# A decoder block in eight cores: split reduced-precision products replaced by plain float32 products

## The chip, the cores and the metric

One Trainium2 chip runs the kernel on its 8 cores. Each core takes 128 of the 1024 tokens, with the 128 tokens before them for the attention window and the convolution, and no core talks to another. Every core reads the whole set of weights, 66 chunks of 1 MB. The metric is the device time in microseconds (us) of the slowest core.

The engines are named as the profile names them: PE (TensorE, matrix products), PEld (its loading of the stationary operand), DVE (VectorE), ACT (ScalarE), POOL (GpSimd) and SP (SyncE, which issues the weight loads).

## The reference, cut to what matters

```python
h = rmsnorm(x, norm1_g)
q, k, v, conv_in, gate_logits = split(h @ w_in)
y_attn = sliding_window_sink_attention(rope(rmsnorm(q)), rope(rmsnorm(k)), v, sinks) @ w_attn_out
glu = a * sigmoid(gt)                              # a, gt = halves of conv_in, 1024 channels each
y = causal_depthwise_conv(glu, conv_w, 31 taps) + conv_b
y_conv = silu(layernorm(y)) @ w_conv_out
x = x + (sigmoid(g_a) * y_attn + sigmoid(g_b) * y_conv) @ w_out
x = x + square(relu(rmsnorm(x) @ w_up)) @ w_down   # 1024 -> 4096 -> 1024
```

Everything is float32, D_MODEL is 1024, with 16 query heads and 4 key/value heads of 64.

## The kernel before

The order of the work is a list of 66 weight chunks, each 128 x 2048 float32 (L57 to L62): six `conv` chunks, two `kv`, four `q`, two more `conv`, eight `gate`, four each of `attn_out`, `conv_out` and `out`, sixteen `up` and sixteen `down`. Each engine has its own hand-written program that walks through this list. PE does chunk i. ACT and DVE do, in step j, what hangs on chunk j - 1 of the list. Small tables say in which step a filler task runs.

SP loads the chunks in order into nine landing buffers `w_raw`, and each load waits until the chunk nine places earlier has been used (semaphore `s_used`).

The eight `conv` chunks are multiplied as they land, in float32: 16 products of 128 x 128 by 128 x 158 each (L405). The trace shows two matmul records for each such product. The other 58 chunks are split. ACT writes a rounded copy `w_hi` in the type float32r (L652, `split_high`), and either POOL (L346, 35 chunks) or DVE (L920, 23 chunks, `DVE_LOW`) writes the rest, `w_lo` = `w_raw` - `w_hi`. The activations are split in the same way (`h_hi` and `h_lo`, `o_`, `c_`, `m_`, `hn_`, `a_`). A product is then the sum of three: activation high by weight high, activation low by weight high, and activation high by weight low (`token_chunk`, L364 and L369; `down`, L521). Such a chunk is 12 products of 128 x 512, with one record each; a `kv` chunk, which is wanted for two blocks of tokens, is 24.

The depthwise convolution has 31 taps over 8 groups of 128 channels. Tap 0 is ACT's (L695). The other 30 taps of three pairs of groups are fused multiply-adds on DVE (L979, 180 instructions), placed by `DVE_TAPS`. For the first pair ACT makes the products (L713) and POOL adds them (L339).

Between the chunks PE does transposes, attention scores (L439) and the mixing of values (L468). It waits there for DVE and ACT: for the head norms (`norm_k`, `norm_q`), the masked scores (`mask_scores`, L1035 to L1040), the layer norm of the convolution (`y_total`, `y_centre`, `square_total`, `layer_norm`), `merge_attention` and `merge_conv`, and the squared ReLU (`relu`, `hidden`).

Of the kernel before, what the change touches and what calls it, by code (L numbers as in the profile page):

```python
# [23 lines left out]
P = 128  # L24
# [37 lines left out]
SLOTS, HI_SLOTS = 9, 5  # L62
# [3 lines left out]
LEAD = 4  # L66
DVE_LEAD = 2
SPLIT_STEP = {6: 4, 7: 5, 8: 5, 9: 6, 10: 7, 17: 14, 18: 15, 26: 21, 27: 22, 28: 23, 32: 29}

WARM_UP = 17  # L70

SPLIT = [i for i, (kind, n) in enumerate(ORDER) if kind != "conv"]
DVE_LOW = [7, 10, 24, 28, 30, 32, 34, 37, 39, 41, 43, 45, 47, 49, 51, 53, 55, 57, 59, 60, 61, 63, 65]
POOL_LOW = [i for i in SPLIT if i not in DVE_LOW]

# [8 lines left out]
POOL_PAIR = 0  # L86
DVE_PAIRS = (1, 2, 3)
PRODUCTS = 8
ACT_TAPS = {2: 10, 3: 2, 4: 5, 6: 1, 8: 5, 9: 2, 10: 3, 13: 2}
POOL_TAPS = {0: 12, 1: 4, 2: 2, 3: 2, 4: 1, 5: 5, 6: 4}  # L90
DVE_TAPS = {4: 10, 5: 5, 6: 9, 7: 8, 8: 2, 10: 3, 12: 7, 14: 6, 15: 6, 16: 11, 17: 14, 18: 3, 19: 6}
# [19 lines left out]
def hybrid_block(nc, x, wts, vecs, rows, tab, out):  # L111
    with ExitStack() as ctx:
# [11 lines left out]
        w_lo = [sb(f"w_lo{i}", 8 * i, [P, CHUNK], F32R) for i in range(SLOTS)]  # L124
        w_hi = [sb(f"w_hi{i}", 8 * (SLOTS + i), [P, CHUNK], F32R) for i in range(HI_SLOTS)]

        x_sb = sb("x_sb", 112, [P, 2, D])
        hn_hi = sb("hn_hi", 112, [P, KC, P], F32R)
        x_scaled = sb("x_scaled", 120, [P, 2, D])
        p_t = [sb(f"p_t{i}", 120 + 4 * i, [P, 2, GRP, P]) for i in range(2)]  # L130
        m_lo = sb("m_lo", 120, [P, KC, P], F32R)
        x2 = sb("x2", 124, [P, D])
        h_t = sb("h_t", 128, [P, KC, 2 * P])
        gates = sb("gates", 128, [P, GATE_W])
        hn_lo = sb("hn_lo", 128, [P, KC, P], F32R)
        h_hi = sb("h_hi", 136, [P, KC, 2 * P], F32R)
        h_lo = sb("h_lo", 144, [P, KC, 2 * P], F32R)
        c_hi = sb("c_hi", 136, [P, KC, P], F32R)
        c_lo = sb("c_lo", 140, [P, KC, P], F32R)
        merged = sb("merged", 144, [P, D])  # L140
        m_hi = sb("m_hi", 148, [P, KC, P], F32R)
        a_hi = sb("a_hi", 136, [P, FC, P], F32R)
# [5 lines left out]
        tap_product = [sb(f"tap_product{i}", 120 + i, [P, 2, P]) for i in range(PRODUCTS)]  # L148
# [14 lines left out]
        o_hi = sb("o_hi", 176, [P, KC, P], F32R)  # L163
        kv_tok = sb("kv_tok", 180, [P, 2, 2 * KV_W])
        o_lo = sb("o_lo", 180, [P, KC, P], F32R)
# [7 lines left out]
        a_lo = sb("a_lo", 176, [P, FC, P], F32R)  # L173
# [28 lines left out]
        s_hhi = sem("h_hi_ready")  # L202
        s_hlo = sem("h_lo_ready")
# [25 lines left out]
        s_olo = sem("o_lo_ready")  # L229
# [13 lines left out]
        s_clo = sem("c_lo_ready")  # L243
# [4 lines left out]
        s_mlo = sem("m_lo_ready")  # L248
# [4 lines left out]
        s_hnlo = sem("hn_lo_ready")  # L253
# [58 lines left out]
        def _(pool):  # L312
# [12 lines left out]
            pool_taps = 0  # L325

            def taps(count):

                nonlocal pool_taps
                pair = y[:, 2 * POOL_PAIR:2 * POOL_PAIR + 2, :]  # L330
                for j in range(pool_taps + 1, pool_taps + count + 1):
                    pool.wait_ge(s_product, j)
                    if j == 1:

                        pool.wait_ge(s_tap0, 2 * POOL_PAIR + 2)
                    else:

# [982 lines left out]
```

## Time and profile before

| | |
|---|---|
| time, median of 3 runs | 337.12 us (336.77 to 337.69) |
| profiled execution, slowest core, first to last instruction | 341.3 us (the eight cores: 335.0 to 341.3) |
| PE busy | 286.6 us, 84% |
| PE weight loading busy | 239.8 us, 70% |
| DVE busy | 275.6 us, 81% |
| ACT busy | 183.7 us, 54% |
| POOL busy | 209.1 us, 61% |
| read from memory | 71.5 MB, 211 GB/s over the span |

The profile gives no time for its execution other than the span. The busy times are of one profiled execution on its slowest core. A busy PE is not a PE at its peak, because its products are pipelined and a record runs on into the next: the time that a product costs is the distance from its start to the next one's start. The profile also gives the TensorE clock that was granted, as a share of full speed.

### The profile page before, as it was taken

How to read it: one execution, taken by the hardware profiler on the slowest of the kernel's cores; microseconds unless marked ns; L12 is line 12 of the kernel's file. 1: busy time of each engine (PE TensorE's matmuls, PEld its weight loads, DVE VectorE, ACT ScalarE, POOL GpSimd, SP SyncE). 2: the span in 40 equal slices, each digit the busy share in tenths (PEclk: the TensorE clock that was granted, in tenths of full speed). 3: DMA queues.
4: the chain of work that ended last, by engine and by line, in shares of the span. 5: the costliest groups of instructions: out<-in, count | busy, mean ns of one | idle time of the engine just before them, and what ended most of it. 6: DMA issues, size and time to landing. Idle time of an engine off the chain costs nothing.

```text
span 341.3 us, 3462 instructions; the slowest of 8 cores (335.0 to 341.3 us)
## 1 busy us (share of the span) xinstructions
PE 286.6 (84%) x1226; PEld 239.8 (70%) x1226; DVE 275.6 (81%) x381; ACT 183.7 (54%) x247; POOL 209.1 (61%) x76
## 2 busy tenths in 40 slices
PE   6799997557687883997299496899599999999996
PEld 6799985345675662986187374688488887888884
DVE  0601699999999999999989879939858898899551
ACT  3847645950522672383168277478357677655600
POOL 1018493999537347749659269599257766771930
PEclk9988886765588586588669879888688888888888
DMA  7999999943333233035507839589588999899001
GB/s 193 324 316 334 346 290 311 355 147 123 125 123 131 118 123 124 0 125 181 187 17 299 301 125 288 202 264 306 205 274 291 299 335 301 291 313 323 1 2 61
DMA packets 10673, 72.29 MB, mean 212 GB/s; under 512 B 1312, under 2 KB 1696, under 8 KB 2080
## 3 DMA queue, kind: packets, MB, share of 16 engines
q1 hardware_dynamic: 10368, 70.82, 62.0%
q10 hardware_dynamic: 288, 1.25, 1.0%
q8 instruction: 10, 0.16, 0.2%
q14 instruction: 7, 0.06, 0.1%
HBM read 71.54 MB, written 0.52 MB: 211 GB/s over the span
## 4 chain that ended last, share of the span: by engine, by line
DVE 47%; PE 37%; DMA 9%; issue 3%; ACT 2%; SPq 2%; DVEq 0%; ACTq 0%
DVE y L979 17%; PE ps L521 15%; PE ps L364 13%; DMA w_raw<-wts 9%; PE ps L369 6%; DVE w_lo L920 6%; DVE minus_top L1039 3%; DVE merged L1118 2%; DVE q_tok L1000 2%; DVE kv_tok L997 2%; DVE probs L1035 2%; DVE sink_term L1040 1%; DVE total L1046 1%; DVE q_tok L1013 1%; PE ps L508 1%
## 5 line engine op out<-in xcount | busy, mean ns | idle before, releaser
L346 POOL TENSOR_TENSOR w_lo<-w_raw,w_hi 128x2048 fp32r<-128x2048 f32 x35 | 176.7, 5058 | 80.8 <-ACT w_hi L652 80.8
L652 ACT ACTIVATE w_hi<-w_raw 128x2048 fp32r<-128x2048 f32 x58 | 109.9, 1908 | 18.6 <-PE ps L521 11.9
L920 DVE TENSOR_TENSOR w_lo<-w_raw,w_hi 128x2048 fp32r<-128x2048 f32 x23 | 95.2, 4156 | 3.8 <-ACT w_hi L652 3.7
L979 DVE SCALAR_TENSOR_TENSOR y<-glu,vec,y 128x128 f32<-128x128 f32 x180 | 68.6, 456 | 0.2 <-ACT y L695 0.2
L339 POOL TENSOR_TENSOR y<-y,tap_product 128x256 f32<-128x256 f32 x30 | 31.3, 1042 | 36.5 <-ACT tap_product L713 33.5
L405 PE MATMUL ps<-h_t,w_raw 128*128 128x158 f32 x256 | 43.0, 341 | 0.0
L405 PEld LDWEIGHTS ps<-h_t,w_raw 128*128 128x128 f32 x256 | 42.6, 227 | 0.0
L369 PE MATMUL ps<-w_lo,h_hi 128*128 128x512 f32 x64 | 22.2, 485 | 10.7 <-DVE w_lo L920 5.4
L369 PEld LDWEIGHTS ps<-w_lo,h_hi 128*128 128x128 f32 x64 | 15.5, 247 | 15.4 <-DVE w_lo L920 6.4
L364 PE MATMUL ps<-w_hi,h_hi 128*128 128x512 f32 x64 | 24.4, 522 | 1.9 <-DVE gates L1055 1.9
L369 PE MATMUL ps<-w_lo,hn_hi 128*128 128x512 f32 x64 | 19.8, 437 | 3.6 <-DVE w_lo L920 3.6
L521 PE MATMUL ps<-w_hi,a_hi 128*128 128x512 f32 x64 | 22.4, 436 | 0.0
L521 PE MATMUL ps<-w_hi,a_lo 128*128 128x512 f32 x64 | 22.2, 433 | 0.0
L364 PE MATMUL ps<-w_hi,h_lo 128*128 128x512 f32 x64 | 21.5, 473 | 0.0
L364 PE MATMUL ps<-w_hi,hn_hi 128*128 128x512 f32 x64 | 20.8, 453 | 0.0
L364 PE MATMUL ps<-w_hi,hn_lo 128*128 128x512 f32 x64 | 20.2, 445 | 0.0
L364 PEld LDWEIGHTS ps<-w_hi,h_hi 128*128 128x128 f32 x64 | 15.8, 261 | 5.8 <-DVE gates L1055 2.4
L521 PE MATMUL ps<-w_lo,a_hi 128*128 128x512 f32 x64 | 19.7, 433 | 0.0
L750 ACT ACTIVATE probs<-probs,minus_top 128x256 f32<-128x256 f32 x16 | 7.9, 496 | 21.1 <-DVE sink_term L1040 21.1
L369 PEld LDWEIGHTS ps<-w_lo,hn_hi 128*128 128x128 f32 x64 | 14.1, 222 | 7.0 <-DVE w_lo L920 4.1
L364 PEld LDWEIGHTS ps<-w_hi,h_lo 128*128 128x128 f32 x64 | 15.8, 248 | 3.8
L713 ACT ACTIVATE tap_product<-glu,vec 128x128 f32<-128x128 f32 x60 | 18.3, 387 | 0.0
(154 smaller groups left out, 406.5 us busy)
## 6 DMA issues: line engine op xcount, KB each, us to landing
w_raw<-wts SPq DMA_DIRECT2D x66, 1024.0 KB, 6.9
row<-rows ACTq DMA_DIRECT2D x1, 1096.0 KB, 13.8
x_sb<-x SPq DMA_DIRECT2D x2, 512.0 KB, 5.9
out<-x SPq DMA_DIRECT2D x1, 256.0 KB, 2.0
vec<-vecs SPq DMA_DIRECT2D x1, 144.0 KB, 6.8
out<-x ACTq DMA_DIRECT2D x1, 128.0 KB, 1.8
out<-x SPq DMA_DIRECT2D x1, 128.0 KB, 1.8
tb<-tab SPq DMA_DIRECT2D x1, 16.5 KB, 6.5
```

Source lines behind the costliest of these rows:

```text
L339: pool.tensor_tensor(pair, pair, tap_product[j % PRODUCTS][:, :, :], ALU.add).then_inc(s_cvp, 1)
L346: pool.tensor_tensor(w_lo[s][:, :], w_raw[s][:, :], high_part(i).bitcast(F32), ALU.subtract).then_inc(s_wlo_pool, 1)
L364: pe.matmul(ps[:, b, :], lhs[:, 4 * kh + k4, t], wh[:, k4, :], start=4 * kh + n == 0, stop=False)
L369: mm = pe.matmul(ps[:, b, :], lhs_hi[:, k, t], wl[:, k4, :], start=False, stop=k == KC - 1)
L405: mm = pe.matmul(ps[:, 4 + 2 * (c % 2) + s, 0:CONV_IN], w[:, s, k, :], h_t[:, k, HALO:2 * P], start=k == 0, stop=k == KC - 1)
L521: mm = pe.matmul(ps[:, 6 + h, :], lhs[:, 2 * d + e, :], rhs[:, e, half(h)], start=start and e == 0, stop=stop and e == 1)
L652: act.activation(high_part(i), w_raw[i % SLOTS][:, :], ACT.Copy).then_inc(s_whi, 1)
L713: ins = act.activation(tap_product[j % PRODUCTS][:, e, :], glu[:, c, j:j + P], ACT.Copy, scale=vec[:, V_TAP + c * TAPS + j:V_TAP + c * TAP ...
L750: act.activation(pr, pr, ACT.Exp, bias=minus_top[:, u, i:i + 1], accum_out=total[:, u, i:i + 1])
L920: dve.tensor_tensor(w_lo[s][:, :], w_raw[s][:, :], high_part(i).bitcast(F32), ALU.subtract).then_inc(s_wlo_dve, 1)
L979: dve.scalar_tensor_tensor(out=y[:, c, :], in0=glu[:, c, j:j + P], scalar=vec[:, V_TAP + c * TAPS + j:V_TAP + c * TAPS + j + 1], in1=y[:, ...
L1039: step(dve.scalar_tensor_tensor(out=neg, in0=top[:, u, :], scalar=-1.0, in1=sinks, op0=ALU.mult, op1=ALU.min))
```

## The change

No weight and no activation is split any more. All 66 chunks are multiplied in float32 straight from the landing buffers, of which there are now fourteen. What were `o_high`, `c_high` and their like become plain stores to `o_tr`, `c_tr`, `m_tr`, `hn_tr`, `a_tr`; the low parts, `w_hi` and `w_lo` are gone. POOL builds the constants at the start and does nothing after. DVE does the 30 taps of all four pairs (240 instructions), placed by `TAP_STEPS`. The layer norm's steps are placed up to two chunks earlier in the list.

```diff
-SLOTS, HI_SLOTS = 9, 5
+SLOTS = 14
-DVE_TAPS = {4: 10, 5: 5, 6: 9, 7: 8, 8: 2, 10: 3, 12: 7, 14: 6, 15: 6, 16: 11, 17: 14, 18: 3, 19: 6}
+PAIRS = KC // 2
+TAP_STEPS = {2: 10, 3: 10, 4: 10, 5: 10, 6: 16, 7: 16, 8: 5, 10: 6, 12: 7, 14: 6, 15: 6, 16: 6, 17: 6, 18: 6}
...
-            for n, i in enumerate(POOL_LOW):
-                taps(POOL_TAPS.get(n, 0))
-                s = i % SLOTS
-                pool.wait_ge(*high_part_ready(i))
-                pool.tensor_tensor(w_lo[s][:, :], w_raw[s][:, :], high_part(i).bitcast(F32),
-                                   ALU.subtract).then_inc(s_wlo_pool, 1)
...
-            def token_chunk(i, kh, banks, lhs_hi, lhs_lo, lo_ready=None, between=None, after=None):
...
-                pe.wait_ge(*high_part_ready(i))
-                for n, (lhs, k4) in enumerate([(lhs, k4) for lhs in (lhs_hi, lhs_lo) for k4 in range(4)]):
...
-                pe.wait_ge(*low_part_ready(i))
+            def whole_chunk(i, kh, banks, lhs=h_t, between=None, after=None):
+                w = w_raw[i % SLOTS][:, :].rearrange("p (k n) -> p k n", k=4)
+                pe.wait_ge(*landed(i))
                 for k4 in range(4):
                     k = 4 * kh + k4
+                    if k4 == after:
+                        between()
                     for b, t in banks:
-                        mm = pe.matmul(ps[:, b, :], lhs_hi[:, k, t], wl[:, k4, :], start=False, stop=k == KC - 1)
+                        mm = pe.matmul(ps[:, b, :], lhs[:, k, t], w[:, k4, :], start=k == 0, stop=k == KC - 1)
                 mm.then_inc(s_used, 1)
...
+                pe.wait_ge(*landed(i))
+                w = w_raw[i % SLOTS][:, :].rearrange("p (k n) -> p k n", k=2)
+                last = d == FC // 2 - 1
+                for h in range(2):
                     for e in range(2):
-                        mm = pe.matmul(ps[:, 6 + h, :], lhs[:, 2 * d + e, :], rhs[:, e, half(h)],
-                                       start=start and e == 0, stop=stop and e == 1)
+                        mm = pe.matmul(ps[:, 6 + h, :], a_tr[:, 2 * d + e, :], w[:, e, half(h)],
+                                       start=d == 0 and e == 0, stop=last and e == 1)
...
-            todo = [(pair, j) for pair in DVE_PAIRS for j in range(1, TAPS)]
+            todo = [(pair, j) for pair in range(PAIRS) for j in range(1, TAPS)]
...
-                    if n == 6:
+                    if n == 4:
                         y_total()
-                        o_low(0)
-                        o_low(1)
+                    if n == 5:
+                        y_centre()
+                        square_total()
                     if n == 7:
-                        y_centre()
                         store_gate(3)
-                        square_total()
+                        layer_norm()
```

How PE's program reads at the end of the first six `conv` chunks, before the change (`w_raw_54` is the landing buffer of the sixth chunk, `w_hi_67` and `w_lo_64` the two parts of the first `kv` chunk, x8 the number of products in a row):

```order
-L405 MATMUL ps<-h_t,w_raw_54 128x158 x16
-L364 MATMUL ps<-w_hi_67,h_hi 128x512 x8
-L364 MATMUL ps<-w_hi_67,h_lo 128x512 x8
-L369 MATMUL ps<-w_lo_64,h_hi 128x512 x8
-L364 MATMUL ps<-w_hi_68,h_hi 128x512 x8
```

And after it, at the same place:

```order
+L326 MATMUL ps<-h_t,w_raw_54 128x158 x16
+L289 MATMUL ps<-w_raw_55,h_t 128x512 x8
+L289 MATMUL ps<-w_raw_56,h_t 128x512 x8
+L289 MATMUL ps<-w_raw_57,h_t 128x512 x4
+L289 MATMUL ps<-w_raw_58,h_t 128x512 x4
```

The first `kv` chunk goes from 24 products in float32r to 8 in float32, and a `q` chunk (`w_raw_57`) from 12 to 4.

DVE's program in the same stretch, before the change (L959 makes the gated input `glu` of one channel group, L979 is one tap of one group, L920 the low part of a weight chunk):

```order
-L959 SCALAR_TENSOR_TENSOR glu<-glu_tanh_95,ps 128x158
-L979 SCALAR_TENSOR_TENSOR y<-glu,vec,y 128x128 x20
-L959 SCALAR_TENSOR_TENSOR glu<-glu_tanh_94,ps 128x158
-L979 SCALAR_TENSOR_TENSOR y<-glu,vec,y 128x128 x10
-L920 TENSOR_TENSOR w_lo_65<-w_raw_56,w_hi_68 128x2048
-L959 SCALAR_TENSOR_TENSOR glu<-glu_tanh_95,ps 128x158
-L979 SCALAR_TENSOR_TENSOR y<-glu,vec,y 128x128 x34
```

And after it:

```order
+L795 SCALAR_TENSOR_TENSOR glu<-glu_tanh_81,ps 128x158
+L815 SCALAR_TENSOR_TENSOR y<-glu,vec,y 128x128 x20
+L795 SCALAR_TENSOR_TENSOR glu<-glu_tanh_80,ps 128x158
+L815 SCALAR_TENSOR_TENSOR y<-glu,vec,y 128x128 x20
+L795 SCALAR_TENSOR_TENSOR glu<-glu_tanh_81,ps 128x158
+L815 SCALAR_TENSOR_TENSOR y<-glu,vec,y 128x128 x20
+L795 SCALAR_TENSOR_TENSOR glu<-glu_tanh_80,ps 128x158
+L815 SCALAR_TENSOR_TENSOR y<-glu,vec,y 128x128 x20
+L795 SCALAR_TENSOR_TENSOR glu<-glu_tanh_81,ps 128x158
+L815 SCALAR_TENSOR_TENSOR y<-glu,vec,y 128x128 x64
```

The taps now begin two channel groups earlier, and 144 of the 240 stand between the second `glu` and the head norms.

## Rows read from the trace of the kernel before

**Rows 1.** The page: span, PE's busy time, and the chain that ended last, by engine

```profile
span 341.3 us, 3462 instructions; the slowest of 8 cores (335.0 to 341.3 us)
PE 286.6 (84%) x1226; PEld 239.8 (70%) x1226; DVE 275.6 (81%) x381; ACT 183.7 (54%) x247; POOL 209.1 (61%) x76
DVE 47%; PE 37%; DMA 9%; issue 3%; ACT 2%; SPq 2%; DVEq 0%; ACTq 0%
```

**Rows 2.** Windows by stage: stretch, busy time (instructions) by engine, clock, DMA, GB/s

```profile
12.23:42.34 30.11, 30.11 (x194) 30.11 (x193) 11.22 (x32) 18.88 (x49) 12.00 (x13) 0.84 0.98 331
42.34:88.94 46.60, 32.42 (x102) 25.04 (x102) 46.43 (x74) 22.51 (x39) 38.28 (x19) 0.69 0.75 243
88.94:103.78 14.84, 13.15 (x69) 12.68 (x69) 14.64 (x33) 8.24 (x13) 6.62 (x4) 0.71 0.26 91
103.78:176.38 72.60, 54.69 (x237) 44.32 (x237) 71.98 (x158) 32.39 (x57) 46.58 (x11) 0.68 0.33 116
176.38:226.86 50.48, 41.17 (x162) 31.80 (x160) 43.03 (x38) 31.30 (x29) 37.10 (x8) 0.87 0.69 236
226.86:286.60 59.74, 56.14 (x225) 46.28 (x224) 46.23 (x29) 40.03 (x39) 40.89 (x9) 0.79 0.86 280
286.60:337.95 51.35, 51.35 (x199) 42.13 (x196) 38.66 (x13) 24.27 (x15) 26.02 (x6) 0.81 0.52 179
337.95:341.30 3.35, 0.01 (x1) 0.00 (x0) 0.88 (x2) 0.00 (x0) 0.00 (x0) 0.81 0.43 157
```

**Rows 3.** Timeline of PE, the `down` chunks: start, length, engine, line, operands, count

```profile
293.68 0.69 PE L521 MATMUL ps<-w_hi,a_hi 128*128 128x512 f32 x2
...
334.64 0.69 PE L521 MATMUL ps<-w_hi,a_hi 128*128 128x512 f32 x2
```

**Rows 4.** Window of PE alone: busy time and records, clock, DMA

```profile
98.50:103.70 5.20, 5.20 (x34) 0.81 0.47 183
```

**Rows 5.** Timeline of PE: a `conv` chunk, scores, a `gate` chunk; then values, transposes

```profile
98.49 5.36 PE L405 MATMUL ps<-h_t,w_raw 128*128 128x158 f32 x32
103.78 1.34 PE L439 MATMUL ps<-k_t,q_t 64*128 64x256 f32 x8
105.05 1.34 PE L364 MATMUL ps<-w_hi,h_hi 128*128 128x512 f32 x4
...
122.74 2.36 PE L468 MATMUL ps<-kv_tok,p_t 128*128 128x64 f32 x16
124.92 1.23 PE L453 MATMUL ps<-ident,probs 128*128 128x128 f32 x8
125.88 1.32 PE L364 MATMUL ps<-w_hi,h_hi 128*128 128x512 f32 x4
```

**Rows 6.** Timeline of DVE: 14 taps and the next instruction; a mask, first and last

```profile
98.37 3.76 DVE L979 SCALAR_TENSOR_TENSOR y<-glu,vec,y 128x128 f32<-128x128 f32 x14
102.05 0.31 DVE L959 SCALAR_TENSOR_TENSOR glu<-glu_tanh,ps 128x158 f32<-128x158 f32 x1
...
110.31 0.41 DVE L1035 CUSTOM_DVE_ANT_0 probs<-ps,mask 128x256 f32<-128x256 f32 x1
...
112.00 0.16 DVE L1040 TENSOR_TENSOR sink_term<-minus_top,sinks_neg 128x4 f32<-128x4 f32 x1
```

**Rows 7.** The page's groups: busy us, mean ns, idle before; taps and POOL's splits

```profile
L346 POOL TENSOR_TENSOR w_lo<-w_raw,w_hi 128x2048 fp32r<-128x2048 f32 x35 | 176.7, 5058 | 80.8 <-ACT w_hi L652 80.8
...
L979 DVE SCALAR_TENSOR_TENSOR y<-glu,vec,y 128x128 f32<-128x128 f32 x180 | 68.6, 456 | 0.2 <-ACT y L695 0.2
```

**Rows 8.** Timeline of POOL and DVE side by side

```profile
105.40 4.54 POOL L346 TENSOR_TENSOR w_lo<-w_raw,w_hi 128x2048 fp32r<-128x2048 f32 x1
105.56 4.47 DVE L1013 TENSOR_TENSOR q_tok<-rope_tmp,rope_tmp 128x64 f32<-128x64 f32 x1
```

**Rows 9.** Waits of PE: who waited for whom, us in total, times, longest

```profile
PE ps L364 <- ACT c_hi L794: 4.4, 1, 4.4
PE ps L364 <- DVE m_lo L1122: 2.9, 1, 2.9
```

More of the change, by code:

```diff
@@ L123, in hybrid_block @@
         w_raw = [sb(f"w_raw{i}", 8 * i, [P, CHUNK]) for i in range(SLOTS)]
-        w_lo = [sb(f"w_lo{i}", 8 * i, [P, CHUNK], F32R) for i in range(SLOTS)]
-        w_hi = [sb(f"w_hi{i}", 8 * (SLOTS + i), [P, CHUNK], F32R) for i in range(HI_SLOTS)]
         x_sb = sb("x_sb", 112, [P, 2, D])
-        hn_hi = sb("hn_hi", 112, [P, KC, P], F32R)
+        hn_tr = sb("hn_tr", 112, [P, KC, P])
         x_scaled = sb("x_scaled", 120, [P, 2, D])
         p_t = [sb(f"p_t{i}", 120 + 4 * i, [P, 2, GRP, P]) for i in range(2)]
-        m_lo = sb("m_lo", 120, [P, KC, P], F32R)
         x2 = sb("x2", 124, [P, D])
         h_t = sb("h_t", 128, [P, KC, 2 * P])
[L134 to L139, printed above, removed]
+        gates = sb("gates", 136, [P, GATE_W])
+        c_tr = sb("c_tr", 128, [P, KC, P])
         merged = sb("merged", 144, [P, D])
-        m_hi = sb("m_hi", 148, [P, KC, P], F32R)
-        a_hi = sb("a_hi", 136, [P, FC, P], F32R)
+        m_tr = sb("m_tr", 148, [P, KC, P])
+        a_tr = sb("a_tr", 136, [P, FC, P])
         glu = sb("glu", 152, [P, KC, CONV_IN])
@@ L324, in _ @@
                                base=0, pattern=[[-1, P]], channel_multiplier=1).then_inc(s_const, 1)
[L325 to L336, printed above, removed]
-                        pool.wait_ge(s_cvp, j - 1)
-                    pool.tensor_tensor(pair, pair, tap_product[j % PRODUCTS][:, :, :], ALU.add).then_inc(s_cvp, 1)
-                pool_taps += count
@@ L601, in _ @@
                         pe.wait_ge(s_chi, kh + 1)
[L602 removed]
+                    whole_chunk(i, kh, [(2 + h, alltok)], c_tr)
                     if n == 2:
@@ L613, in _ @@
                         pe.wait_ge(s_mhi, kh + 1)
-                    between, after = (lambda: turn_x2(0), 4) if n == 3 else (None, None)
-                    token_chunk(i, kh, [(h, alltok)], m_hi, m_lo, (s_mlo, kh + 1), between, after)
+                    between, after = (lambda: turn_x2(0), 2) if n == 3 else (None, None)
+                    whole_chunk(i, kh, [(h, alltok)], m_tr, between, after)
                     if n == 0:
@@ L1128, in residual @@
                 dve.tensor_tensor(x2[:, half(h)], ps[:, h, :], x_sb[:, OWN, half(h)], ALU.add).then_inc(s_x2, 1)
-            def hn_low(h):
-                for k in range(4 * h, 4 * h + 4):
-                    dve.wait_ge(s_hnhi, k // 2 * 2 + 2)
-                    dve.scalar_tensor_tensor(out=hn_lo[:, k, :], in0=x2_turned(k),
-                                             scalar=vec[:, V_N2 + k:V_N2 + k + 1], in1=hn_hi[:, k, :].bitcast(F32),
-                                             op0=ALU.mult, op1=ALU.subtract).then_inc(s_hnlo, 1)
             def inverse_mean_square():
@@ L1224, in _ @@
                         hidden(n - FG)
-                    if 2 <= n < FG:
-                        a_low(n - 2)
-                    if n == 2 * FG - 1:
-                        a_low(FG - 2)
-                if (kind, n) == ("down", 0):
-                    a_low(FG - 1)
-                taps(DVE_TAPS.get(j, 0))
-                if (kind, n) == ("out", 2):
-                    hn_low(0)
-                if j + DVE_LEAD in DVE_LOW:
-                    split_low(j + DVE_LEAD)
+                taps(TAP_STEPS.get(j, 0))
             for cols in OUT_PIECES:
```

222 lines of the change are left out of this document (42 added, 180 removed).

## The prediction

> **What bounds the kernel now.** I read the page first: PE is busy 84% of 341.3 us, but the chain that ended last runs 47% through DVE and only 37% through PE [rows 1]. An average over stages cannot settle that, so next came windows cut where PE changes its work [rows 2]. They show two kernels in one. Up to 42.34 us (six conv chunks), and from 286.60 to 337.95 (down), PE has no idle time: 30.11 busy of 30.11, and 51.35 of 51.35. Between 42.34 and 176.38 it works 32.42 of 46.60, 13.15 of 14.84 and 54.69 of 72.60 us, while DVE is never free (46.43, 14.64 and 71.98). The clock granted to PE there averages 0.69, 0.71 and 0.68, against 0.81 in the full stages: after each idle stretch it falls to the 1.2 GHz level, so PE's busy time there is itself inflated. PE waits for DVE in the middle and for nobody at the end. Last came the distances between starts in the timelines.
>
> **Prices of PE's work.** In down, the chunks that start at 293.68 and 334.64 are 13 apart: 40.96 us, 3.15 a chunk, and by its 12 products 0.263 us for 512 columns in float32r, at clock 0.81 [rows 2, 3]. Float32 products of 512 columns don't occur, so I bound them by the nearest ones. A conv chunk (16 products of 158 columns) lasts from 98.49 to 103.78, 5.29 us or 0.331 a product, at the same clock [rows 4, 5]: 2.09 ns a column, switch to the next work included. Four times the float32r price per column (0.513 ns) is 2.05. For 512 columns that is 1.05 to 1.07 us. The scores (four products of 256 columns, two side by side because each uses half the rows) last 103.78 to 105.05 [rows 5]: 0.635 a pair, 2.48 ns a column. So the upper end is 1.27 us a product; but that group pays a switch of some 0.2 us for only two pairs, and I take the conv row, the steadier one: 1.05. Below 1.05 I see no reason at this clock. A chunk of four float32 products is then 4.20 us against 3.15 for twelve in float32r. The 240 products cost 252 us where 720 cost 189: **63 us more work for PE at the same clock**.
>
> The Trainium skill, "FP8 and Floating Point Precision", section "TensorE Precision Notes", states that true float32 takes four passes through the array; three reduced products would be three. By that rule alone, on a PE that is the bound throughout, the change costs its full 63 us and the kernel takes about 400. The rows agree with the price, but not with the premise, since PE waits in the middle.
>
> **The sum by stage**, at clock 0.81 and with PE never waiting (small items from [rows 5]: four score products 1.27, a unit's values 2.18 from 122.74 to 124.92, eight transposes 0.96, so 0.12 each):
>
> - Start and six conv chunks, to 42.34: unchanged, float32 before and after.
> - kv and q: eight chunks' worth (a kv chunk counts double), 33.6, and four transposes, 0.5: 34.1 against 46.60, so -12.5.
> - Two conv chunks at 5.29 and four transposes: 11.1 against 14.84, -3.7.
> - Gates and attention: 8 x 4.20 + 4 x (1.27 + 2.18 + 0.96) + 12 transposes and two mean products, 2.0 = 53.2 against 72.60, -19.4.
> - attn_out, conv_out, out: 12 x 4.20 + 12 transposes, 51.8 against 50.48, +1.4.
> - up: 16 x 4.20 + 32 transposes, 71.0 against 59.74, +11.3.
> - down: 16 x 4.20 + 4 transposes, 67.7 against 51.35, +16.4.
> - Tail after the last product: 3.35 as before.
>
> Net -6.5: a span of about 335 us against 341.3. The 35.6 us won where PE waited pay for 29.1 us lost where it did not.
>
> **Does PE really stop waiting?** This is the step on which all rests.
>
> *DVE's load.* Its 23 splits and all low parts go, and 60 taps come. Fourteen taps start at 98.37 and the next instruction at 102.05: 0.263 us each when nothing disturbs them [rows 6], so 60 add 15.8 us. The mean of all 180 is 68.6 / 180 = 0.381 [rows 7], because some instructions stand still for 4 to 5 us. In one of them a rope addition of 64 columns takes 4.47 us beside a split by POOL, and ends when that does [rows 8]. With POOL idle I take 0.263.
>
> The Trainium skill, "SBUF — State Buffer", section "Who interferes with whom", has VectorE instructions with two SBUF inputs contend with GpSimd instructions that read SBUF; the rows agree.
>
> *Conv stage.* After the second conv chunk DVE has 20 taps and a glu per chunk: 20 x 0.263 + 0.23 = 5.5 us, while PE takes some 5.2. Four such steps put DVE about 2 us behind; PE asks for a glu only two chunks later, so nothing waits. Then 64 taps, 16.8 us, end at about 62, as ACT finishes the squares of the keys (kv ends at 42.34 + 16.8 = 59.1). The head norms have until 76 for k (PE turns k after q) and 82 for the first q.
>
> *Gates.* Between two gate chunks PE now has 4.20 + 1.27 + 2.18 + 0.96 = 8.6 us. DVE has a mask (110.31 to about 112.16, 1.85 us), 12 taps (3.2) and one or two stores (about 2): 7. The mask and the exponentials are wanted only after the next gate chunk. So DVE stays ahead.
>
> *Later.* The layer norm starts two gates earlier and hides under gate and attn_out chunks, 4.2 us each; the waits for c_hi (4.4) and m_lo (2.9) [rows 9] lose their cause, since m_lo is gone and c is ready some chunks early. What is late next is PE itself.
>
> *Loads.* At 331 GB/s [rows 2] a chunk of 1.05 MB takes 3.2 us, below both 4.2 and 5.2; fourteen buffers run further ahead than nine. Hidden; without that cover PE would be paced by 3.2 us a chunk, still less. ACT loses 58 copies, and its stores keep their places. POOL's removal costs nothing.
>
> **From profile to measured time.** The median was 337.12 for a profiled span of 341.3, 4.2 less. If the changed kernel keeps that distance it measures 331; if the distance came from waits and hand-overs, which a dense PE stream has not, it measures 335. I take 334.
>
> **Rivals.**
>
> 1. *DVE becomes the bound (slower).* If the stalls are not POOL's, a tap stays at 0.381 us. The 154 taps ahead of the first norm then take 58.7 us; with the glus and sums, DVE begins the norm of k at about 83 instead of 66 and ends near 88, where PE wants it at 76: 12 to 13 us of wait, 348 us in the same terms. It decides once a tap costs more than about 0.32. For it: DVE is the chain's main engine. Against: the undisturbed 0.263 and the stall beside POOL [rows 6, 8].
> 2. *The hand-overs stay (about the same to slower).* Each of 58 chunks pays the 0.2 us switch seen at the scores, up to 12 us; or waits such as those of c_hi and m_lo [rows 9] survive, 7 us, and drop the clock after them. Half of either gives 340. Against: in down the chunks follow each other with nothing between [rows 3].
> 3. *The clock rises (much faster).* Two engines fall almost silent. Attn_out to out ran at 0.87 on average, so above 0.81 in parts [rows 2]. The 252 us at full clock would be 205: up to 47 us less, and in half of the stages 23, so 311. Against: in the first stage, all float32, the average is 0.84 and with PE full 0.81 [rows 4]. The Trainium skill, "TensorE: Matmul & The Clock Gate", section "Seeing it yourself", calls the 13/16 clock a peak-current limit that is data-dependent; by it less current elsewhere could lift it. The trace has it in down to the very end, when DVE, ACT and POOL do little, and does not support that.
> 4. *The change misses its mark:* PE's float32 work is already the bound of the middle too, and the time rises towards 400. The idle 14, 2 and 18 us of PE and the low clock there [rows 2] speak against it.
>
> **Chances.** PE-bound at 0.81, 334 us: 0.70, by itself 330 to 338. Rival 1: 0.07. Rival 2: 0.12. Rival 3: 0.08. Rival 4 and the rest: 0.03. The range 329 to 342 takes in the main case and most of rival 2. A change under 0.3% (336.1 to 338.1) could not be told from none. Faster 0.60: most of the main case (0.52) and rival 3. Same 0.17 and slower 0.23: the upper part of the main case, shared between them, and rivals 2, 1 and 4.
>
> **What would show it.** In the changed profile: PE busy near 97% at a mean clock of 0.81 to 0.82; the chain of waits almost wholly PE; up and down chunks 4.2 us apart; taps 0.263 us apart with no instruction of 4 us on DVE; kv to the end of q near 34 us. A wait of PE for kv_tok or glu would speak for rival 1, gaps at chunk borders for rival 2, clock 1.0 in up or down for rival 3. A float32 product of 512 columns that starts more than 1.1 us after the one before would make the prediction wrong at its root.

## The result and the profile after

The changed kernel takes 306.97 us (median of 4 runs, 306.02 to 307.39) against 336.94 measured beside it: a ratio of 0.910 (95% interval 0.907 to 0.912), 30 us faster. The forecast was 334 with a range of 329 to 342, so the time lies far below it. The profiled execution spans 301.7 to 305.2 us by core. Neighbouring cores (0 and 1, 2 and 3, and so on) share a granted clock, and it can differ between pairs and between runs of one kernel, so spans by core are given beside medians where it matters.

The page of the changed kernel: the span, the busy time by engine, the granted clock in 40 slices, the chain by engine, and the two groups that answer to [rows 7]:

```profile
span 304.9 us, 2718 instructions; the slowest of 8 cores (301.7 to 305.2 us)
PE 298.0 (98%) x986; PEld 167.8 (55%) x986; DVE 115.6 (38%) x394; ACT 58.7 (19%) x127; POOL 1.6 (1%) x11
PEclk9798888888889999998999898989898989999999
PE 94%; DMA 2%; DVE 1%; ACT 1%; issue 0%; DVEq 0%; SPq 0%; ACTq 0%
L815 DVE SCALAR_TENSOR_TENSOR y<-glu,vec,y 128x128 f32<-128x128 f32 x240 | 64.3, 343 | 2.7 <-ACT y L577 2.7
L289 PE MATMUL ps<-w_raw,hn_tr 128*128 128x512 f32 x128 | 63.2, 652 | 0.0
```

The waits of PE (us in total, times, longest) and the windows by stage, both of core 4, in the columns of [rows 2]. The cuts are the starts of kv, of the last two conv chunks, of the gates, attn_out, up and down:

```profile
PE ps L310 <- ACT x_scaled L556: 2.0, 1, 2.0
PE ps L299 <- POOL mean_w L270: 1.4, 1, 1.4
...
43.30:77.40 34.10, 34.10 (x70) 14.67 (x69) 32.06 (x125) 5.28 (x10) 0.00 (x0) 0.81 1.00 329
77.40:88.40 11.00, 11.00 (x70) 10.83 (x68) 7.17 (x25) 3.70 (x7) 0.00 (x0) 0.81 1.00 338
88.40:134.00 45.60, 45.52 (x209) 27.31 (x209) 32.59 (x120) 20.09 (x52) 0.00 (x0) 0.99 0.75 246
134.00:179.40 45.40, 45.40 (x109) 20.38 (x108) 11.20 (x21) 6.42 (x14) 0.00 (x0) 0.93 0.93 272
179.40:245.30 65.90, 65.90 (x161) 30.19 (x160) 6.01 (x11) 9.88 (x21) 0.00 (x0) 0.88 0.90 258
245.30:301.50 56.20, 56.20 (x134) 24.76 (x132) 1.45 (x2) 1.41 (x3) 0.00 (x0) 0.99 0.20 59
```

Taps in the timeline of its DVE (start, length, what, count), which answer to [rows 6]:

```profile
59.90 2.71 DVE L815 SCALAR_TENSOR_TENSOR y<-glu,vec,y 128x128 f32<-128x128 f32 x10
```

On this core PE's only waits are before the first conv product. The chain that was 47% DVE [rows 1] is 94% PE. Where the clock column reads 0.81, the stage lasts what the sum said: 34.1 and 11.0 us (forecast 34.1 and 11.1). Where it reads more, the stage is shorter: 45.6, 45.4, 65.9 and 56.2 us against forecasts of 53.2, 51.8, 71.0 and 67.7. Those four differences add up to 30.6 us, and the span is 30 us below the forecast of 335. With the clocks of that column in place of 0.81 the sum would have given 43.5, 45.1, 65.4 and 55.4: three stages to within 0.8 us, and the gates 2 us too short. A wrong clock is thus the error of the span, all but some 4 us by which the stages, the start and the tail are longer than that sum, half of it in the gates. Why the clock was wrong, and what the change does at one and the same clock, is what the experiments are for.

### The profile page after: what moved, and what is told of

It reads as the page before. It is cut to its first block, busy times and chain, and to the rows that moved or that the text cites. A ratio compares the mean times of both kernels' runs of the same rounds, so it can differ in the third digit from the quotient of the medians.

```text
span 304.9 us, 2718 instructions; the slowest of 8 cores (301.7 to 305.2 us)
## 1 busy us (share of the span) xinstructions
PE 298.0 (98%) x986; PEld 167.8 (55%) x986; DVE 115.6 (38%) x394; ACT 58.7 (19%) x127; POOL 1.6 (1%) x11
## 4 chain that ended last, share of the span: by engine, by line
PE 94%; DMA 2%; DVE 1%; ACT 1%; issue 0%; DVEq 0%; SPq 0%; ACTq 0%
PE ps L289 54%; PE ps L440 18%; PE ps L326 13%; PE ps L389 2%; DMA x_sb<-x 2%; PE ps L360 1%; PE ps L428 1%; PE ps L374 1%; PE ps L310 1%; DVE y_sum L909 1%; ACT y_sq L633 0%; PE ps L418 0%; PE ps L344 0%; PE ps L411 0%; ACT junk L551 0%; ACT x_scaled L556 0%
## 5 line engine op out<-in xcount | busy, mean ns | idle before, releaser
L289 PE MATMUL ps<-w_raw,hn_tr 128*128 128x512 f32 x128 | 63.2, 652 | 0.0
L289 PE MATMUL ps<-w_raw,h_t 128*128 128x512 f32 x128 | 63.1, 650 | 0.0
L440 PE MATMUL ps<-w_raw,a_tr 128*128 128x512 f32 x128 | 55.9, 598 | 0.0
L289 PEld LDWEIGHTS ps<-w_raw,hn_tr 128*128 128x128 f32 x128 | 26.0, 208 | 31.1 <-issue 31.1
L289 PEld LDWEIGHTS ps<-w_raw,h_t 128*128 128x128 f32 x128 | 25.9, 208 | 30.9 <-issue 30.9
L440 PEld LDWEIGHTS ps<-w_raw,a_tr 128*128 128x128 f32 x128 | 24.4, 192 | 30.0 <-issue 30.0
L289 PE MATMUL ps<-w_raw,o_tr 128*128 128x512 f32 x32 | 15.6, 650 | 0.0
L289 PE MATMUL ps<-w_raw,m_tr 128*128 128x512 f32 x32 | 15.5, 635 | 0.0
L289 PE MATMUL ps<-w_raw,c_tr 128*128 128x512 f32 x32 | 14.1, 592 | 0.0
L389 PEld LDWEIGHTS ps<-kv_tok,p_t 128*128 128x128 f32 x64 | 7.6, 192 | 1.6 <-issue 1.6
```

The costliest lines, as they stand in the source:

```text
L289: mm = pe.matmul(ps[:, b, :], lhs[:, k, t], w[:, k4, :], start=k == 0, stop=k == KC - 1)
L389: mm = pe.matmul(ps[:, 2 + u % 2, i * HD:(i + 1) * HD], p_t[u % 2][:, b, i, :], kv_tok[:, b, KV_W + kv * HD:KV_W + (kv + 1) * HD], start=b ...
L440: mm = pe.matmul(ps[:, 6 + h, :], a_tr[:, 2 * d + e, :], w[:, e, half(h)], start=d == 0 and e == 0, stop=last and e == 1)
```

## Experiments

The experiments ran on five chips, with the kernel before measured beside them on each (337.2 to 339.5 us). Chips are named by their numbers: 15 (e1 to e4), 6 (e5 to e7 and the first control), 10 (e8, e9, second control), 11 (e10, e11, third control) and 3 (e3, e6 and e8 again, and the kernel before, traced again). By the mean clock of a pair one can tell whether it had a long stretch at 0.81: the changed kernel reads 0.99 or more without one and about 0.90 with one.

**Controls: the changed kernel again.**

> The changed kernel itself, as a control beside the other runs of this set, since the granted clock of the same stages differed between the chips seen so far (0.81 from 20 to 90 us in one profile of it, 1.0 in the conv stage of three later kernels with the same stage). Theory A (the clock falls with the load of all engines): mostly 1.0 in down, 0.5 nowhere after the start, 285 to 307 us depending on the chip. Theory D (the clock is a matter of chip and moment, not of the kernel): the same granted clocks as the kernel with dead work, run beside it.

> The changed kernel once more, as the measure for the two beside it. If the granted clock is a matter of the moment and the chip, its time may again be anywhere between 288 (clock 1.0 throughout, as the last control) and 334 us (0.81 throughout, as predicted); if it belongs to the program, it repeats 307 or 288.

> The changed kernel again, as the measure for the clock of the hour: 285 us of span on a pair of cores with clock 1.0 throughout, 308 to 313 us on a pair that gets one 160 us block at 0.81.

Measured: 287.9 us on chip 6, 314.0 on chip 10, 306.9 on chip 11. Here are windows of core 4 in the first control (gates; attn_out to out; up; down; a piece of down), and of core 2 in the second (from the conv stage to 300 us, cut where the clock changes):

```profile
78.40:124.30 45.90, 45.05 (x209) 27.03 (x209) 34.47 (x128) 20.14 (x53) 0.00 (x0) 1.00 0.92 313
124.30:166.80 42.50, 42.50 (x109) 19.41 (x108) 11.19 (x21) 6.39 (x14) 0.00 (x0) 1.00 0.90 284
166.80:225.30 58.50, 58.50 (x162) 27.48 (x161) 6.01 (x11) 9.82 (x21) 0.00 (x0) 1.00 0.92 290
225.30:280.80 55.50, 55.50 (x134) 24.49 (x132) 1.44 (x2) 1.41 (x3) 0.00 (x0) 1.00 0.19 64
...
251.00:275.00 24.00, 24.00 (x57) 10.64 (x56) 0.00 (x0) 0.00 (x0) 0.00 (x0) 1.00 0.00 0
```

```profile
17.40:177.40 160.00, 160.00 (x578) 98.68 (x577) 101.23 (x364) 37.21 (x84) 0.00 (x0) 0.81 0.81 271
177.40:300.00 122.60, 122.60 (x319) 56.38 (x319) 8.78 (x15) 13.55 (x29) 0.00 (x0) 1.00 0.61 197
```

One program has three patterns of the clock. Chip 6 grants 1.0 (the 2.4 GHz level in full) almost from start to end. Chip 10 grants 0.81 to one to three of the four pairs for one long stretch, in this trace from 17.4 to 177.4 us, and 1.0 after that; a core without that stretch spans 284 to 287 us there, one with it 308 to 313. Chip 11 alternates as the first trace did, so the long stretches that were expected there did not come. PE is busy without a gap on both sides of each change, and in the second control cores 0 and 1 stay at 1.00 through the same stretch of the same work, so nothing that PE did before explains it.

The kernel before shows that the program counts as well, on some chips. It reads about 0.89 for a pair without a long stretch and 0.85 or less with one (its trace on chip 3, below). By that measure 26 of its 28 pairs had one on chip 15, and 26 of 28 on chip 6, where the changed kernel had none in 16. On chips 10 and 3 the two kernels do not differ so clearly: 18 of 28 and 50 of 92 for the kernel before, 12 of 24 for the changed kernel on chip 10 (it was not run on chip 3).

**e1, e5, e7: dead work beside up and down.** A copy on ScalarE for each chunk, and an addition on VectorE or GpSimd for about every second one, into tiles that nothing reads.

```diff
+ if "ACT" in DEAD and j in DEAD_STEPS:
+     act.activation(dead_act[:, :], dead_in[:, :], ACT.Copy).then_inc(s_dact, 1)
...
+ dve.tensor_tensor(dead_dve[:, :], dead_in[:, :], dead_in[:, :], ALU.add).then_inc(s_ddve, 1)
...
+ pool.tensor_tensor(dead_pool[:, :], dead_in[:, :], dead_in[:, :], ALU.add).then_inc(s_dpool, 1)
```

> The changed kernel with dead work beside PE through up and down: one ScalarE copy of 128x2048 in each of 28 steps, and in each step an addition of 128x2048 on VectorE (15) or GpSimd (13), as many and as large as the splits before; PE's float32 products are untouched. Theory A (what draws the clock down to 0.81 is the load of all engines together, so quiet engines freed it): clock back to 0.81 through up and down, down 67 us instead of about 55, up about 71 instead of 66, time about 323. Theory B (it is the kind of product: the float32r stream loads PE more than float32): no change, down near 55 us, time 307 to 309. Theory C (it is the data: half of the squared-ReLU activations are zero): no change, as B.

> The changed kernel with only ScalarE's part of the dead work in up and down: 28 copies of 128x2048, one in each step. Theory A: ScalarE's copies are a part of the load, so the clock in up and down lies between the control's and that of all three engines (0.81): the time is 5 to 15 us above the control. Theory D: as the control within 2 us when both have undisturbed runs.

> The changed kernel with only VectorE's and GpSimd's part of the dead work in up and down, 15 and 13 additions of 128x2048. Theory A: clock in up and down below the control's, 5 to 20 us above the control, and with ScalarE's part alone the two add up to the kernel with all three. Theory D: as the control.

Measured: e1 335.1 us median (313.1 to 337.2) on chip 15. Core 0: up before and after the clock falls, then down:

```profile
170.00:181.20 11.20, 11.20 (x31) 5.17 (x30) 3.26 (x5) 6.58 (x10) 4.41 (x1) 1.00 0.84 244
181.20:237.90 56.70, 56.70 (x131) 25.68 (x130) 20.02 (x14) 30.37 (x26) 21.89 (x7) 0.81 0.82 244
237.90:305.80 67.90, 67.89 (x134) 28.70 (x132) 17.49 (x9) 25.98 (x16) 21.29 (x6) 0.81 0.16 50
```

The clock falls to 0.81 some 6 us after the dead work sets in (at about 175 us), on the six cores that had not had such a stretch, and down then lasts 67.9 us: the 67.7 of the forecast. Cores 4 and 5 had had theirs from 21 to 180 us; they went back to 1.0 and stayed there for the rest of the program, beside the same dead work. In all, 19 of the 20 pairs of cores in e1's five runs had a mean clock under 0.95; of e3's 24 and e2's 16 on the same chip, 3 and 2. Load on the other engines thus made a stretch all but sure there, but it did not hold the clock down on every core. The median of 335.1 is above theory A's 323 because most runs had a pair with two stretches, an early one and one under the dead work. The parts, on chip 6, did far less: e5 289.8 us with no such pair in 16, e7 301.0 (289.1 to 312.7) with 2 of 16; their runs without a stretch lie within 3 us of the control. Since neither ran on chip 15, which engine counts stays open.

**e2 and e3: kind of product and data.** e2 gives up and down twelve float32r products a chunk on one fixed weight tile; e3 lets down multiply hn_tr in place of a_tr.

```diff
- mm = pe.matmul(ps[:, 6 + h, :], a_tr[:, 2 * d + e, :], w[:, e, half(h)],
+ mm = pe.matmul(ps[:, 6 + h, :], hn_tr[:, (2 * d + e) % KC, :], w[:, e, half(h)],
```

```diff
+ w = w_fix[:, :].rearrange("p (k n) -> p k n", k=2)     # e2: w_fix, hn_tr and a_tr are float32r
+ for r, e in [(r, e) for r in range(3) for e in range(2)]:
```

> The changed kernel with up and down in float32r, twelve products of 512 columns per chunk as before the change, but all on one weight chunk rounded once, so that no engine splits anything there; loads and waits stay. It does not compute the MLP: every chunk of up and down uses the same weights. Theory A: the engines are still quiet, so the clock is 1.0 through down and as high as in the changed kernel in up; a chunk takes 2.6 to 2.9 us, down 42 us, time about 270. Theory B: the float32r stream brings the clock to 0.81 in up and down, 3.15 us a chunk, down 51 us, up 55, time about 290. Theory C: up at 0.81 as with float32r before, down at 1.0, time about 280.

> The changed kernel, but down multiplies the normalised activations of up (dense, no zeros) by the down weights instead of the squared-ReLU ones, half of which are zero. It does not compute the MLP's second product. Theory A and B: no change, clock 1.0 in down, 55 us, time 307. Theory C: the clock falls to 0.81 for most of down, up to 67 us, time up to 318.

> e3 again (down multiplies the normalised activations, all of them nonzero, in place of the squared relu, half of which is zero; so it leaves out the use of the hidden values). Theory C (data): on a chip that grants 0.81 in short stretches up to the end of up and 1.0 in down, as in the first trace of the changed kernel, down now gets such stretches too: 56 us become 60 to 64. On a chip that grants 1.0 or 160 us stretches it tells nothing new. If the data don't matter, down stays at 1.0 on either.

Measured: e2 267.5 us, clock 1.0 in three runs of four, and 289.3 in the fourth, where two pairs had a stretch. So float32r products alone do not bring 0.81. e3 287.5 to 288.2 us with clock 1.0 and about 310 in runs where a pair had the long stretch; on chip 3 314.1, with down at 1.0 on all cores. Down with dense data ran at full clock, so on these chips the clock of down does not hang on the zeros. Neither chip grants the short stretches of the first trace, where down stood at 0.99 after an up at 0.88, so for such a chip theory C is untested.

**e4: GpSimd busy in the middle.** Sixteen dead additions of 128x2048 from kv to the last gate, on a copy of one chunk loaded apart, with two landing buffers fewer.

```diff
- SLOTS = 14
+ SLOTS = 12
+ for n, j in enumerate(range(6, 22)):
+     pool.wait_ge(s_used, j)
+     pool.tensor_tensor(dead_pool[:, :], dead_in[:, :], dead_in[:, :], ALU.add).then_inc(s_dpool, 1)
```

> The changed kernel with 16 dead additions of 128x2048 on GpSimd from kv to the last gate chunk (and twelve landing buffers to make room, one more load of 1 MB), nothing else changed. Theory of the shared path (GpSimd's large two-input operations hold up VectorE's two-input ones and the reverse, which made the stalls before): VectorE instructions of 2 to 5 us return, taps average above 0.30 us, PE waits for VectorE several times between 43 and 130 us, time 310 to 325. Rival (the stalls before came from the order of the waits, not from GpSimd): taps stay 0.268 us apart, PE does not wait, time 307.

Measured: 354.4 us median, 336.6 in the run without any 0.81 stretch. That run is 49 us above the first control, and as much above e3's run without one on the same chip (287.5), which differs from the changed kernel only in what down multiplies. Core 0 spans 332.8 us: PE's longest wait, POOL's and DVE's main groups, ten taps in a row, and the window from there to attn_out:

```profile
PE ps L349 <- DVE kv_tok L863: 24.7, 1, 24.7
...
L290 POOL TENSOR_TENSOR dead_pool<-dead_in 128x2048 f32<-128x2048 f32 x16 | 73.9, 4622 | 95.6 <-DMA dead_in<-wts 42.9 <-PE ps L302 39.9 <-PE ps L339 11.8
...
L828 DVE SCALAR_TENSOR_TENSOR y<-glu,vec,y 128x128 f32<-128x128 f32 x240 | 93.9, 467 | 2.7 <-ACT y L590 2.7
...
64.52 18.95 DVE L828 SCALAR_TENSOR_TENSOR y<-glu,vec,y 128x128 f32<-128x128 f32 x10
...
66.00:172.40 106.40, 66.79 (x281) 44.87 (x282) 92.33 (x194) 23.93 (x59) 53.24 (x15) 0.74 0.48 166
```

This is the middle of the kernel before, rebuilt in the changed one: taps at a mean of 467 ns (343 without GpSimd), ten of them in 18.95 us where the changed kernel takes 2.71, PE idle for 40 of 106 us and its clock down to 0.74. PE waits 0.5 us for a load in all, so the two landing buffers fewer are not the cause. Work that nobody reads costs 49 us, two thirds of its own 73.9. The expectation of 310 to 325 was too low: one wait (24.7 us, for the norm of k) took half.

**e6, e8, e9: three products again, without GpSimd.** e6 is the changed kernel with up and down split as before, all low parts on VectorE, three chunks ahead. e8 gives every second low part to GpSimd. e9 splits from attn_out on.

```diff
+ SPLIT = list(range(AT["up", 0], N_CHUNKS))      # e9: AT["attn_out", 0]
+ if j + DVE_LEAD in SPLIT:                        # e8: in DVE_LOW, SPLIT[1::2]
+     dve.tensor_tensor(w_lo[i % SLOTS][:, :], w_raw[i % SLOTS][:, :], high_part(i).bitcast(F32), ALU.subtract)
...
+ for i in POOL_LOW:                               # e8 alone, SPLIT[::2]
+     pool.tensor_tensor(w_lo[i % SLOTS][:, :], w_raw[i % SLOTS][:, :], high_part(i).bitcast(F32), ALU.subtract)
```

> The changed kernel up to the output projection, and up and down split as before the change, but with all low parts on VectorE (2.3 us each, three chunks ahead) and GpSimd idle; nine landing buffers. Theory A: the splits' load brings the clock to 0.81 in up and down, where a chunk is 3.15 us against 3.43 (float32 at 1.0) to 4.20 (float32 at 0.81): 32 x 3.15 + 5 = 106 us for both against 121 in the first profile of the changed kernel and 115 at full clock; 5 to 15 us faster than the control. Theory D: the clock is the control's, a chunk takes 2.6 to 3.15 us, 15 to 25 us faster than the control. Should VectorE not keep up (2.3 us of split, 0.7 of hidden and 0.7 of low part per chunk pair against 3.15), PE waits for w_lo and the gain is less.

> e6 again: 265 us at clock 1.0; on a chip with short stretches of 0.81, some 15 us more by the measure of the changed kernel (307 against 288, 6%): 280 to 284 us, still below both kernels.

> e6 (float32 up to out, up and down in three float32r products, 265 us) with one thing changed: GpSimd makes the low part of every second chunk of up and down, as it does in the kernel before, instead of VectorE. Theory A (the clock is held down when TensorE, ScalarE, VectorE and GpSimd all work): 0.81 through up and down, 28 chunks x (3.15 - 2.6 us) = +15 us at least, and 280 to 300 us with what VectorE and GpSimd cost each other. Theory D (the clock is a matter of chip and moment, not of the program): as e6, 265 to 268 us, if GpSimd's 128x2048 subtraction (4 to 5 us for every 5.2 us) keeps up. If GpSimd's instruction takes over 5.2 us beside VectorE's, TensorE waits for it, the time goes by GpSimd's mean duration x 14, and the row of TensorE's waits names GpSimd.

> e8 again, beside e6 on the same chip: the two differ in GpSimd's sixteen low parts alone. Theory A: more of up and down at 0.81 in e8 than in e6, above all in down, which e10 had at 1.0 with GpSimd idle. Theory D: equal clocks, and e8 8 to 10 us later on equal clocks, from the waits that GpSimd's and VectorE's slower subtractions bring.

> e6 with the three-product form from attn_out on (twelve chunks more: attn_out, conv_out, out), low parts on VectorE alone, GpSimd idle. At clock 1.0 a chunk in three float32r products takes about 2.6 us and in float32 3.43 us: 12 x 0.83 = 10 us less, so 255 us, if VectorE (taps until gate, then a 2 us subtraction per chunk beside the layer norm and merges) hides it. Rival: VectorE is late in attn_out, where the swish, the low parts of c and o and the merges stand in its row, and gives back 3 to 8 us: 258 to 263 us, and TensorE's waits name VectorE there.

Measured: e6 265.2 us on chip 6 (ratio to the kernel before 0.778, 0.773 to 0.782) where the changed kernel takes 287.9. It beats both kernels there. On chip 3 it takes 288.6, above the 280 to 284 expected, because that chip gives a pair one long stretch and not short ones; the changed kernel itself was not run there, but e3, which differs from it in down's data alone, takes 314.1. e8 takes 297.5 on chip 10 and 295.0 on chip 3, e9 280.6 on chip 10. Up and down of e6 (chip 3, core 0), then of e8 (chip 3, core 2), with the subtractions of each:

```profile
167.10:259.30 92.20, 92.20 (x422) 75.51 (x420) 80.00 (x57) 65.03 (x53) 0.00 (x0) 1.00 0.84 282
...
L1090 DVE TENSOR_TENSOR w_lo<-w_raw,w_hi 128x2048 fp32r<-128x2048 f32 x32 | 72.8, 2285 | 6.6 <-ACT w_hi L794 6.4
```

```profile
167.90:268.70 100.80, 94.71 (x422) 76.37 (x420) 93.79 (x42) 65.14 (x53) 90.76 (x14) 0.98 0.78 257
...
L299 POOL TENSOR_TENSOR w_lo<-w_raw,w_hi 128x2048 fp32r<-128x2048 f32 x16 | 100.1, 6289 | 161.1 <-ACT w_hi L806 161.1
L1102 DVE TENSOR_TENSOR w_lo<-w_raw,w_hi 128x2048 fp32r<-128x2048 f32 x16 | 80.3, 5035 | 5.1 <-ACT w_hi L806 5.0
```

Thirty-two low parts take VectorE 72.8 us alone; with GpSimd's help sixteen take it 80.3. The helper saves nothing and makes the two stages 8.6 us longer, as the expectation of e8 again said (8 to 10). The clock is 1.00 and 0.98 on these cores, with all four engines at work in e8, so theory A in its simple form falls: the load of e8 does not bring 0.81 there, that of e1 on chip 15 did. The two differ in the kind of product too (float32r in e8, float32 in e1), and e8 did not run on chip 15, so which of these matters is open. Over both chips, 22 of e8's 40 pairs had a stretch; of the second control's and e6's 48 pairs on chips 10 and 3, 23.

e9 missed: cores without a stretch span 262 to 266 us, no less than e6's 261 to 264. Its wait on core 4, and the window of conv_out:

```profile
PE ps L443 <- DVE merged L995: 4.7, 1, 4.7
...
137.50:156.10 18.60, 13.30 (x53) 10.41 (x52) 18.57 (x13) 13.74 (x9) 0.00 (x0) 0.91 0.91 300
```

VectorE is busy for 18.57 of 18.60 us there and PE for 13.30. The rival of that run named the right wait and was too small: it had VectorE give back 3 to 8 of the 10 us that the cheaper products should win, and nothing of them was left.

**e10, e11 and the kernel before, traced again.** e10 is the kernel before with all low parts and taps on VectorE; e11 is the kernel before with up and down in float32, their code as in the changed kernel.

```diff
+ DVE_LOW = SPLIT                                        # e10
+ DVE_PAIRS = (0, 1, 2, 3)
+ ACT_TAPS, POOL_TAPS = {}, {}
...
+ SPLIT = [i for i, (kind, n) in enumerate(ORDER) if kind not in ("conv", "up", "down")]   # e11
```

> The kernel before with GpSimd idle: all low parts of the weights and all taps on VectorE, every product split as before. Theory F (it is GpSimd's work, and the stops that it brings TensorE, that lose the kernel before its clock and its time): no more 0.81 than in the control beside it, cores of an undisturbed pair at clock 0.97 or more with a span of 255 to 275 us, so 280 to 300 us for the slowest core if some pair gets a block. Theory G (splitting everything, with ScalarE and VectorE busy from start to end, is what the clock pays for): 0.81 on all cores, mean clock under 0.9, 310 to 325 us. Rival on VectorE: it holds 64 us of taps and 60 low parts x 2 us = 120 us beside 50 us of other work, and may itself be late in kv and gate: TensorE's waits then name VectorE.

> The kernel before up to out, with GpSimd's taps and low parts as they were, then up and down in float32 as in the changed kernel. If the first part leaves the clock as it finds it: up and down at 1.0, 28 x 3.43 us = 96 us in place of 111 us, so about 325 us. If the 0.81 of the second part is an after-effect of the first (blocks of 160 us that begin there): up and down at 0.81, 28 x 4.2 us + transposes = 128 to 139 us in place of 111 us, so 355 to 368 us. A mixture by pairs of cores would give the slowest core's time, near the upper number.

> The kernel before itself, for its trace beside the others of this call. If GpSimd's work is what holds down at 0.81 (theory A), its down stands at 0.81 while that of e6 beside it stands at 1.0. If the chip decides alone (theory D), both stand at the same clock. Its time: 337 to 339 us either way, as in all calls so far.

Measured on chip 11, where the kernel before takes 337.2 us and the changed one 306.9: e10 297.9 us (ratio 0.884, 0.882 to 0.886), e11 355.6 (1.054, 1.051 to 1.057). On chip 3 the kernel before takes 337.4. e11's up and down, core 4:

```profile
227.90:294.60 66.70, 66.70 (x161) 30.43 (x160) 6.01 (x11) 9.75 (x20) 0.00 (x0) 0.87 0.75 262
294.60:350.10 55.50, 55.50 (x134) 24.53 (x132) 1.44 (x2) 1.45 (x3) 0.00 (x0) 1.00 0.46 153
```

Float32 in up and down costs 18 us by these medians, and if the two parts of the change add up, the rest of it is worth 49 (30.3 and 18.4). The windows come near that: from the start of up to the end this core takes 125.6 us, at 0.87 and then 1.0, and the kernel before takes 105.7 at 0.98 in the trace below, 20 us less. Taking all work from GpSimd and splitting every product as before is worth 39 by itself. e10 fits theory F in its time and not in its clock (0.88 to 0.91, not 0.97): this chip's short stretches and 1.2 GHz after PE's waits for VectorE remain. e11's time touches the lower edge of 355 to 368, yet not by the way foreseen: up ran at 0.87 and down at 1.0, so no stretch is carried over from the first part. Its other expectation, 325, was wrong from the start. It counted 28 chunks in up and down where there are 32 (so did that of e8), and it set them against the 111 us of [rows 2], a price of the kernel before at clock 0.80.

The kernel before on chip 3, core 0, which spans 331.2 us with no 0.81 at all: from kv to attn_out, to up, and to the end; and PE's first three waits:

```profile
42.40:174.60 132.20, 91.31 (x392) 74.55 (x391) 131.20 (x261) 61.56 (x105) 89.66 (x32) 0.81 0.46 157
174.60:225.50 50.90, 37.78 (x154) 28.99 (x153) 44.71 (x36) 29.43 (x29) 37.54 (x8) 0.93 0.72 228
225.50:331.20 105.70, 96.67 (x425) 76.42 (x423) 92.88 (x46) 65.31 (x54) 84.06 (x14) 0.98 0.77 253
...
PE ps L369 <- DVE w_lo L920: 12.7, 10, 5.7
PE ps L439 <- DVE sink_term L1040: 7.1, 3, 3.2
PE ps L477 <- DVE o_tok L1049: 6.7, 1, 6.7
```

Its cores 2 to 7 have 0.81 up to about 177 us between PE's waits, and span 331.9 to 333.3, one or two us more than core 0; core 1, without any 0.81 either, spans 335.8. The mean of 0.81 in the first row is no throttled stretch but a mixture of 1.0 and of 0.5 (1.2 GHz) after PE's idle time. The kernel before hardly feels the throttle ahead of up, where PE waits for VectorE; up, down and the tail feel it (105.7 us here at 0.98, 114.4 at 0.80 in [rows 2]). Up and down with GpSimd at work stand at 0.98 here, so theory A does not hold for the kernel before on this chip; in the trace of [rows 2] they stood at 0.79 and 0.81.

## Why the prediction was wrong, by its steps

- *What bounds the kernel before: right.* PE waits for DVE in the middle and for nobody in down; e4 (GpSimd's work put in, 49 us more) and e10 (taken out, 39 us less) show that GpSimd's work is behind it.
- *The price of a float32 product: right at its clock.* In the after trace kv and q last 34.1 us at 0.81, e1's down 67.9. At clock 1.0 a chunk of four takes 3.43 us (in the piece of down above, 56 weight loads in 24.00 us, two a product: 0.857 each), and 4.20 / 3.43 = 1.22.
- *Does PE stop waiting: right.* Taps run at 0.27 us (ten in 2.71 us), no instruction of 4 us is left on VectorE, and loads hide. Only at clock 1.0 does the norm of k come 1.9 us late and a mask 0.6, as PE is faster.
- *The failed step: "at clock 0.81".* The sum by stage took 0.81 for the whole kernel, though the changed one got 0.91 to 0.93 on average in its first trace and 1.0 on chip 6. Rival 3 named the right term and nearly its price: a span of 335 less 47 is 288, and chip 6 gives 284 to 286; its half price, 311, is near the 307 first measured. Its reason, that two engines fall silent, is shown only in part: dead work brought 0.81 back on chip 15 (e1), and the kernel before has the long stretch far more often on chip 6, but e8 and the kernel before on chip 3 run up and down near 1.0 with all engines at work. The chance of 0.08 was the mistake, and with it the lower end of the range.
- *From span to time: 3 us off.* The forecast took 1 us off the span of 335, since the first profile of the kernel before was 4.2 us longer than its median. But the profiled run of the changed kernel measured 306.86 for a longest span of 305.2, 1.7 more, and the first control 288.27 for 285.7. So the first profile had most likely caught an execution slower than the three that were timed, with up and down at 0.79 to 0.81 on all eight cores.
- *Why that chance was so low.* I read the clock on the slowest core alone and took it for a property of the work. The trace of the kernel before held a warning. Windows of its cores 0 and 3 in the conv stage:

```profile
17.00:42.00 25.00, 24.72 (x174) 23.69 (x172) 10.23 (x27) 16.60 (x45) 14.39 (x14) 1.00 0.99 330
...
17.00:42.00 25.00, 25.00 (x157) 25.00 (x156) 7.17 (x24) 14.77 (x44) 11.66 (x13) 0.81 0.98 330
```

  The same float32 work at the same time of one execution ran at 1.0 on one pair of cores and at 0.81 on the other three. So the argument "against" from the first stage held for six cores of eight. Its other half, 0.81 "in down to the very end, when DVE, ACT and POOL do little", was read wrongly: over down as a whole DVE is busy for 38.66 of 51.35 us and ACT and POOL for about half [rows 2]; they are nearly idle only after 330 us. In up and down no core of that trace shows 1.0, so only another execution could have shown it there.
- *What the sum missed besides.* The two kernels feel the clock differently. At 1.0 on both, the change brings 46 us (331.2 against 285); with 0.81 throughout it would bring 6.5, by the sum of the forecast, which no run shows as a whole. Up to attn_out the forecast wins 35.6 us; at full clock it is about 50 (attn_out begins at 174 us in the kernel before on chip 3 and at 124 in the first control), because there VectorE sets the pace of the kernel before and PE's clock that of the changed one.
- *The rule named in rival 3.* The Trainium skill, "TensorE: Matmul & The Clock Gate", section "Seeing it yourself", has 13/16 of the clock as a peak-current limit that depends on the data. 0.81 is the level seen, and e1 agrees with a limit that answers to load; e8 on chips 10 and 3 does not. That it depends on the data no run here shows: down ran at 1.0 with zeros and without. With one program it came and went by chip and pair.

Open: why chip 11 and that of the first measurement grant short stretches of 0.81 and the others one long one, what starts it on a pair, why the load of e1 brings it on chip 15 and that of e8 does not on chips 10 and 3, and which of the three engines in e1 counts. So it is shown that the clock made the error, and not what made the clock.

## What to carry over

Before a sum is made "at the clock of the trace", read the granted clock of every core, not of the slowest: where equal work ran at two clocks, the sum needs two columns, and the kernel that waits for another engine feels the slower one least. Give the change a price for each part of the kernel: here dropping GpSimd's work paid 39 us by itself (e10), and float32 in up and down, which came in the same change, cost 18 (e11). A helper engine that slows the busy one down is measured by what both finish in a time, not by what it takes over.

## What the runs showed of the hardware that I had not expected

- The same program took 287.9, 306.9 and 314.0 us on three chips, and 307.0 at first, all by the granted clock, while the kernel before took 337 to 339.5 each time.
- Two neighbouring cores share it: in every trace the 0.81 stretches of a pair begin and end within 0.3 us of one another, apart from times when one of the two is at 1.2 GHz. A neighbouring pair can be at 1.0 meanwhile.
- A long stretch at 0.81 that no time at 1.2 GHz interrupts lasts 159 to 161 us wherever both of its ends are in a trace (second control 160.0, cores 4 and 5 of e1 159.4).
- A dead GpSimd addition of 4.6 us on average (3.7 in e1) cost the kernel two thirds of its length in e4, with no data shared; VectorE's subtraction of 128x2048 goes from 2.29 us alone to 5.04 us beside GpSimd's, which itself takes 6.29.
